# Two transformer blocks in one kernel: z read back at once, the delta rule's entry reordered, the first norm without rings

### What does this kernel compute?

```python
def first_block(...):
    h_res = jnp.concatenate([meta, x], axis=1)
    for l in range(DEPTH):
        h = rmsnorm(h_res, norm1_w[l])
        proj = h @ w_in[l]
        (q, k, v, z, b_raw, a_raw, sc_b, sc_c, sc_x, gate_a, gate_b) = jnp.split(proj, SPLIT_POINTS, axis=-1)
        o_dn = gated_deltanet_bidir(q, k, v, z, b_raw, a_raw, dn_conv_w[l], A_log[l], dt_bias[l], dn_norm_w[l])
        y_a = o_dn @ w_branch_dn[l]
        y_b = (sc_b * depthwise_conv_centred(sc_c * sc_x, sc_conv_w[l])) @ w_branch_sc[l]
        merged = jax.nn.sigmoid(gate_a) * y_a + jax.nn.sigmoid(gate_b) * y_b
        h_res = h_res + merged @ w_out[l]
        h2 = rmsnorm(h_res, norm2_w[l])
        gu = h2 @ w_gate_up[l]
        h_res = h_res + (jax.nn.silu(gu[..., :D_FF]) * gu[..., D_FF:]) @ w_down[l]
...
def gated_deltanet_bidir(q, k, v, z, ...):
...
    o = (o_fwd + o_bwd)[:, META_PAD:]
    o = o * lax.rsqrt(jnp.mean(o * o, axis=-1, keepdims=True) + RMS_EPS) * norm_w.astype(f32)
    o = o * jax.nn.silu(z.reshape(Bsz, L, DN_HEADS, DN_DV).astype(f32))
```

### Which lines change?

The first norm keeps eight squares and eight scaled tiles instead of two of each; DVE adds the squares, so PE sums once; three of the eight low parts are formed by DVE. The turning of the gates and their sums move one block later on PE, ACT and DVE. In the delta rule's entry ACT's second exponential comes a block sooner, DVE scales the head of m = 12 ahead of its first delta work, and the spread of step 1's decay, its rows and the subtraction move in the order. z comes back in one transfer, issued by ACT ahead of the gates. ACT's wait at the start of a segment for the last post goes, and its wait before each copy out asks for one post more.

```diff
+    z_again = place("z_again", [P, 8 * SEQ], F32, phase_at)
+    norm_sq = [place(f"norm_sq{m}", [P, T], F32, b_at + m * F) for m in range(KT)]
+    scaled = [place(f"scaled{m}", [P, T], F32, b_at + (KT + m) * F) for m in range(KT)]
...
 def products
-                pe.wait_ge(nlo, KT * fresh + kk + 3)
+                pe.wait_ge(nlo, KT * fresh + (KT + 2 if fresh == 0 else kk + 3))
 def act_segment
-        if posts:
-            act.wait_ge(post_done, before[name] + 2)
...
-                act.wait_ge(post_done, before[name] + j + 1)
+                act.wait_ge(post_done, j + (before[name] + 2))
...
+    def pe_norm(pe):
+        pe.wait_ge(nused, KT - 1)
         for h in range(2):
-            mm = pe.matmul(ps[:, 4 + h, 0:HT], ones[:, :], nsqr[u][:, h * HT:(h + 1) * HT],
-                           start=m == 0, stop=m == KT - 1)
+            mm = pe.matmul(ps[:, 4 + h, 0:HT], ones[:, :], norm_sq[0][:, h * HT:(h + 1) * HT], start=True, stop=True)
...
     def act_norm(act):
         for m in range(KT):
             if m % 2 == 0:
                 act.wait_ge(x_in[m // 2], 16)
-            norm_square(act, m, m % 2)
+            act.activation(norm_sq[m][:, :], tile_at(res, m), ACT.Square).then_inc(nsq, 1)
         norms["act"] += 1
+        split_hi(act, Blk(0, 0))
         act.wait_ge(nsum, norms["act"])
...
+    def dve_norm_total(dve):
+        for m in range(1, KT):
+            dve.drain()
+            dve.wait_ge(nsq, m + 1)
+            dve.tensor_tensor(norm_sq[0][:, :], norm_sq[0][:, :], norm_sq[m][:, :], ALU.add).then_inc(nused, 1)
...
+    LOWS_ON_DVE = 3
+    def low_part(e, m):
+        e.wait_ge(nhi, m + 1)
+        e.tensor_tensor(tile_at(xal, m), scaled[m][:, :], tile_at(xah, m).bitcast(F32), ALU.subtract
+                        ).then_inc(nlo, 1)
+    def dve_norm_apply(dve):
+        for m in range(KT):
+            dve.scalar_tensor_tensor(scaled[m][:, :], tile_at(res, m), gains[:, m:m + 1], rstd[:, :], ALU.mult,
+                                     ALU.mult).then_inc(nscaled, 1)
+        for m in range(LOWS_ON_DVE):
+            low_part(dve, m)
+    def act_norm_apply(act):
+        for m in range(KT):
+            act.wait_ge(nscaled, m + 1)
+            act.activation(tile_at(xah, m), scaled[m][:, :], ACT.Copy).then_inc(nhi, 1)
+    def pool_norm_apply(pool):
+        for m in range(LOWS_ON_DVE, KT):
+            low_part(pool, m)
...
 def pe_qkv                                     def act_qkv
-            if j == 6:                         -            if j == 7:
+            if j == 7:                         +            if j == 8:
                 pe_prep_turn(pe)                                act_prep_turned(act)
-            if j == 8:                         -            if j == 9:
+            if j == 9:                         +            if j == 10:
                 pe_prep_sums(pe)                                act_prep_sums(act)
 def dve_qkv
-            if j == 9:
+            if j == 10:
                 dve_prep_sums(dve)
...
-        for m in range(8, 12):
+        for m in range(8, 13):
             apply(m)
         next(steps)
-        for m in range(12, 16):
+        for m in range(13, 16):
             apply(m)
...
 def pe_delta
-            if t + 1 < STEPS:
+            if inner and t + 1 < STEPS:
                 each(spread_decay, t + 1)
...
                 each(turn_k, t)
+            if t == 0:
+                each(spread_decay, 1)
 def pool_delta
+            if t == 0:
+                each(decay_rows, 1)
             if t < STEPS:
                 each(decay_q, t)
...
-            if t + 1 < STEPS:
+            if 0 < t and t + 1 < STEPS:
                 each(decay_rows, t + 1)
 def act_delta
         each(decay_diff, 0)
-        yield
         act.drain()
         each(exp_diff, 0)
+        yield
         each(exp_decay, 0)
...
-            if t + 1 < STEPS:
+            if inner and t + 1 < STEPS:
                 each(decay_diff, t + 1)
...
                 each(k_tokens, t)
+            if t == 0:
+                each(decay_diff, 1)
 def dve_delta
+            if t == 1:
+                each(decayed_qk, 0)
             if ahead:
                 each(lower, t)
-            if inner:
+            if t > 1 and inner:
                 each(decayed_qk, t - 1)
 def act_gates
-            if 9 <= j <= 12:
-                for m in (2 * j - 18, 2 * j - 17):
-                    act.wait_ge(post_done, m + 1)
-                    act.dma_start(live_stage(m % 2), z_out[m]).then_inc(z_back[m % 2], 16)
 def dve_gates
-            dve.wait_ge(z_back[m % 2], 16 * (m // 2 + 1))
-            g = live_stage(m % 2)
+            dve.wait_ge(z_back, 16)
+            g = z_again[:, m * SEQ:(m + 1) * SEQ]
 def act_sc
-        act.wait_ge(post_done, before["sc"] + 2)
 ACT's program, after the delta rule, ahead of act_gates
+            for u in range(2):
+                act.wait_ge(z_stored[u], 16 * 4)
+            act.dma_start(z_again[:, :].rearrange("p (k t) -> p k t", t=SEQ), z_out.rearrange("k p t -> p k t")
+                          ).then_inc(z_back, 16)
```

More of the change, by code:

```diff
@@ L349, in build_program @@
     assert ri.pos[0] <= b_at + 2 * KT * F
-    nsqr = [place(f"nsqr{u}", [P, T], F32, a_at + u * F) for u in range(2)]
+    norm_sq = [place(f"norm_sq{m}", [P, T], F32, b_at + m * F) for m in range(KT)]
+    scaled = [place(f"scaled{m}", [P, T], F32, b_at + (KT + m) * F) for m in range(KT)]
     rq = region(phase_at + 17 * F)
@@ L399, in build_program @@
     d_cut, d_x0 = sem("blocks_cut"), sem("blocks_placed")
-    z_stored, z_back = both("z_stored"), both("z_back")
+    z_stored, z_back = both("z_stored"), sem("z_back")
     d_in, d_y, d_yout = map(sem, ("blocks_in", "blocks_inverted", "blocks_out"))
@@ L431, in build_program @@
     norms = {"pe": 0, "act": 0, "dve": 0}
-    applied = {"act": 0, "dve": 0, "pool": 0}
     phases = {"pe": 0, "act": 0, "dve": 0, "pool": 0}
@@ L699, in add_residual @@
         return post
-    def norm_sum(pe, m, u):
-        pe.wait_ge(nsq, m + (KT * norms["pe"] + 1))
+    def pe_norm(pe):
+        pe.wait_ge(nused, KT - 1)
         for h in range(2):
-            mm = pe.matmul(ps[:, 4 + h, 0:HT], ones[:, :], nsqr[u][:, h * HT:(h + 1) * HT],
-                           start=m == 0, stop=m == KT - 1)
[L708 to L712, removed]
+            mm = pe.matmul(ps[:, 4 + h, 0:HT], ones[:, :], norm_sq[0][:, h * HT:(h + 1) * HT], start=True, stop=True)
         norms["pe"] += 1
[L714 to L718, removed]
+        mm.then_inc(nsum, 1)
     def act_norm(act):
@@ L842, in dve_meta @@
         dve.tensor_reduce(total_g[:, 0:NMETA], meta_sq[:, :].rearrange("p (k t) -> p t k", t=NMETA), AX.X, ALU.add)
[L844 to L892, removed]
     def act_softplus(act, y):
@@ L964, in pe_qkv @@
                 sums(SUM_BLOCK[j] // 2)
-            if j == 6:
+            if j == 7:
                 pe_prep_turn(pe)
-            if j == 8:
+            if j == 9:
                 pe_prep_sums(pe)
@@ L1021, in act_qkv @@
                 silu(j - 2)
-            if j == 7:
+            if j == 8:
                 act_prep_turned(act)
-            if j == 9:
+            if j == 10:
                 act_prep_sums(act)
@@ L2945, in _ @@
         def _(pe):
-            for ring in (nused, hused):
-                pe.sem_inc(ring, 2)
+            pe.sem_inc(hused, 2)
             pe.wait_ge(prep_dve_ones, 1)
@@ L2989, in _ @@
             act_norm(act)
-            split_hi(act, Blk(0, 0))
-            act_norm_apply(act, xah)
+            act_norm_apply(act)
             loaded(act)
@@ L3040, in _ @@
             dve.drain().then_inc(prep_dve_ones, 1)
+            dve_norm_total(dve)
             dve.wait_ge(gains_in, 16 * len(scales))
-            for i in range(4):
-                dve.wait_ge(x_in[i], 16)
             dve.tensor_tensor(gmix[:, :], gains[:, 2 * KT:3 * KT], gains[:, 3 * KT:4 * KT], ALU.mult)
@@ L3047, in _ @@
             dve_norm(dve)
-            dve_norm_apply(dve, 0)
+            dve_norm_apply(dve)
             loaded(dve)
@@ L3090, in _ @@
             split_lo(pool, Blk(0, 0))
-            pool_norm_apply(pool, xah, xal)
+            pool_norm_apply(pool)
             loaded(pool)
```

### Where does the old version spend its time?

One profiled execution on the slowest core, in us unless ns is written; L12 is line 12 of the kernel. 1 busy time (PEld: TensorE's weight loads), 2 busy tenths in 40 slices (PEclk: granted clock), 3 DMA queues, 4 the chain that ended last, 5 costly groups with the idle time before them and its releaser, 6 DMA issues.

```text
span 2773.5 us, 47729 instructions
## 1 busy us (share of the span) xinstructions
PE 2620.6 (94%) x17707; PEld 2279.8 (82%) x17707; DVE 1407.5 (51%) x2080; ACT 988.1 (36%) x1809; POOL 1093.2 (39%) x564
## 2 busy tenths in 40 slices
PE   6998899998999999999898999999999999999998
PEld 5887798877987778887778679999999976777786
DVE  4765567614337642424778547245367234635532
ACT  4563434222222422223333763221233366422221
POOL 3333444333434444444437124444444311444443
PEclk8999999999999999999999999999999999999999
DMA  2222100123222222222211002222222200222222
GB/s 98 71 77 90 25 13 13 20 93 106 91 91 88 96 91 91 93 96 96 78 39 62 1 24 85 90 91 88 87 89 80 84 24 2 91 91 91 91 99 91
DMA packets 89092, 202.33 MB, mean 73 GB/s; under 512 B 36309, under 2 KB 38407, under 8 KB 88945
## 3 DMA queue, kind: packets, MB, share of 16 engines
q1 hardware_dynamic: 82844, 192.72, 21.5%
q10 hardware_dynamic: 6100, 7.58, 0.8%
HBM read 194.34 MB, written 5.92 MB: 72 GB/s over the span
## 4 chain that ended last, share of the span: by engine, by line
issue 55%; PE 18%; POOL 13%; DVE 6%; POOLq 3%; ACT 2%; DVEq 1%; ACTq 0%
POOL wl L514 12%; PE ps L550 8%; PE ps L1337 5%; POOLq L2466 2%; DVE work L2369 1%; DVE cout L1073 1%; DVE top L2366 1%; PE ps L1454 1%; PE ps L1453 1%; POOL xbl L2475 1%; PE ps L2122 1%; ACT dec L1592 0%; POOLq L130 0%; POOLq L2474 0%; ACT dec L1585 0%
## 5 line engine op out<-in xcount | busy, mean ns | idle before, releaser
L514 POOL TENSOR_TENSOR wl<-wraw,wh 128x1024 fp32r<-128x1024 f32 x353 | 878.4, 2489 | 1225.6 <-ACT wh L506 1225.6
L506 ACT ACTIVATE wh<-wraw 128x1024 fp32r<-128x1024 f32 x353 | 372.3, 1055 | 587.2 <-PE ps L550 481.7
L550 PE MATMUL ps<-xah,wh 128*128 128x264 f32 (+1 forms) x2672 | 505.3, 330 | 29.9 <-POOL wl L514 15.0
L550 PE MATMUL ps<-xah,wl 128*128 128x264 f32 (+1 forms) x2672 | 491.1, 324 | 0.0
L550 PE MATMUL ps<-xal,wh 128*128 128x264 f32 (+1 forms) x2672 | 487.8, 323 | 0.0
L550 PEld LDWEIGHTS ps<-xah,wh 128*128 128x128 f32 x2672 | 410.3, 191 | 83.6 <-issue 16.9
L550 PEld LDWEIGHTS ps<-xah,wl 128*128 128x128 f32 x2672 | 406.1, 190 | 41.2 <-issue 0.8
L550 PEld LDWEIGHTS ps<-xal,wh 128*128 128x128 f32 x2672 | 403.6, 189 | 40.7
L698 DVE TENSOR_TENSOR res<-res,stage 128x512 f32 (+3 forms) x112 | 81.9, 731 | 441.9 <-ACT stage L614 441.9
L550 PE MATMUL ps<-xbh,wh 128*128 128x264 f32 (+1 forms) x1392 | 273.4, 336 | 16.5 <-POOL wl L514 15.9
L550 PE MATMUL ps<-xbh,wl 128*128 128x264 f32 (+1 forms) x1392 | 270.1, 334 | 0.0
(11 more groups left out here) (378 smaller groups left out, 2949.7 us busy)
## 6 DMA issues: line engine op xcount, KB each, us to landing
wraw<-in_w SPq DMA_DIRECT2D x353, 512.0 KB, 3.2
res<-in_x SPq DMA_DIRECT2D x4, 528.0 KB, 5.6
z_out<-stage ACTq DMA_DIRECT2D x8, 256.0 KB, 2.1
res<-in_x ACTq DMA_DIRECT2D x1, 2048.0 KB, 7.9
stage<-z_out ACTq DMA_DIRECT2D x8, 256.0 KB, 2.6
out<-res SPq DMA_DIRECT2D x1, 2048.0 KB, 7.0
block_out<-yy SPq DMA_DIRECT2D x18, 56.0 KB
block_in<-mt SPq DMA_DIRECT2D x60, 8.0 KB
```

Of the source, the lines that this page charges most:

```text
L506: act.activation(wh[:, s * DM:(s + 1) * DM], wraw[:, s * DM:(s + 1) * DM], ACT.Copy).then_inc(hi_done, 1)
L514: pool.tensor_tensor(wl[:, s * DM:(s + 1) * DM], wraw[:, s * DM:(s + 1) * DM], wh[:, s * DM:(s + 1) * DM].bitcast(F32), ALU.subtract).then ...
L550: mm = pe.matmul(ps[:, 2 * s + h, 0:width], ws[:, s * DM + kk * P:s * DM + (kk + 1) * P], x[:, at:at + width], start=(h not in [o[0] for o ...
```

### What were the times without the change?

| | |
|---|---|
| time, median of 3 runs | 2771.14 us (2770.98 to 2774.56) |
| the profiled execution | 2775.23 us, span 2773.5 us |
| PE busy | 2620.6 us (94%) |
| DVE / ACT / POOL busy | 1407.5 / 988.1 / 1093.2 us |
| mean granted TensorE clock | 0.977 |
| weights: 353 loads of 512 KB | 3.2 us to landing |
| idle of PE at L550 put down to `wl` (L514) | 30.9 us, 22 times |

### What did the forecast say?

Matmuls were taken to set the pace nearly everywhere, so only TensorE's idle time could be won. Terms of 10 + 5 + 8 + 4 + 11 + 8 = 46 us gave a likeliest 2727 us, range 2716 to 2745.

### What happened to the run time?

The edit saved 1.6% of the run time.

| | before | changed |
|---|---|---|
| time, median of 4 runs | 2772.65 us (2770.98 to 2774.56) | 2729.45 us (2727.54 to 2730.98) |
| ratio to before, 95% interval | | 0.9844 (0.9827 to 0.9861) |
| the profiled execution's span | 2773.5 us | 2729.2 us |
| PE busy | 2620.6 us | 2599.9 us |
| span less PE busy | 152.9 us | 129.3 us |

A forecast was written before the change was run, and what follows sets the result against it.

The forecast's parts named there:

- First norm: First norm at kernel start: scaling starts some 2 us sooner, first block ends near 35.5 instead of 45.54 us; 10 us gained.
- Gate sums: Gate sums one block later: TensorE's 4.6 us wait for gdec goes; entered in the sum as 5 us.
- z and the delta rule's entry: Delta rule's entry: a 7.3 us wait, about 1 us of slow matmuls and a 4.4 us wait go; summed as 8 and 4.
- the 7.3 us wait: Delta rule's entry: TensorE waits for qkv's thirteenth head while VectorE is in the first delta step; scaling it first removes this.
- the reordered decay rows and spread: Delta rule's entry: decay rows before decayed q, transposes before spread, remove a 4.4 us wait; say 4 us.
- z in one transfer: Gates: ScalarE no longer holds weight roundings behind stores of z; stalls and slow matmuls there go, about 11 us.
- The two stalls of 3.6 us: Gates: a 3.58 us stall at 648 with slow matmuls, and two like it around the gates; about 11 us in all.
- Starts of segments: Segment starts: dropping ScalarE's wait returns 8 of the 22 us that TensorE waits for weights' low parts outside the gates.
- The stricter wait before each copy out: Copies out: strongest way to a slower kernel; 0.5 us on each of 112 blocks costs 56 us, giving 2781 us.

### Why was the prediction right, and where its terms were wrong?

The time was forecast at 2727 us with a range of 2716 to 2745 us, and 2729.45 us were measured, against 2772.65 us before (ratio 0.9844, 0.9827 to 0.9861). The claim was that only idle time of TensorE can be won, its matmuls being left as they are, and that the change takes several waits away. The waits did go, but the claim holds for about half of the gain: of the 44.3 us between the two traces, 23.6 us are idle time (152.9 to 129.3 us). Of the other 20.7 us, 7.2 us are the first norm's sum, which TensorE makes with 4 matmuls in place of 32, and 13.5 us are the same matmuls run less often at half the clock (mean granted clock 0.977 and 0.987). The main cause of the gain is that ScalarE, VectorE and GpSimd hand TensorE its data in time at five kinds of places; the waits ahead of the weights' blocks behind the first, for their low parts or for the data, fell from 31.5 to 16.8 us. The largest part by measurement is the wait at the starts of segments: with it alone put back the kernel took 2744.12 us.

The sum of 46 us came close partly by luck: several of its terms were off, and they offset each other.

- **First norm, 10 us forecast, 5.5 us found.** This step took the durations of the kernel before (0.73 us for a scaling, 1.28 us for a low on GpSimd) and let VectorE and GpSimd work side by side. They hold each other up. Eight scalings took 7.62 us and not 5.8; with all lows on VectorE and GpSimd out of the way they took 5.53 us. Both form lows at 1.8 us each where VectorE alone takes 0.70 us (measured with all eight lows on VectorE), and one of VectorE's adds took 2.67 us and not 0.71 beside GpSimd's rounding rest, which the change had moved there; so, with TensorE's sum of 2.10 us still behind the last add, scaling began at 24.76 us, 0.6 us later than before and not 2 us sooner. Nor was it idle time that was won: up to the second block TensorE's busy time fell from 21.05 to 13.12 us, and its idle time rose from 24.3 to 26.8 us. The last products of the block start at 37.66 us; with the lows on VectorE alone they start at 35.12 us. The Trainium skill says why, in "SBUF — State Buffer", section "SBUF: two separate sides": the two engines share a port pair as an exclusive lock, and an operation of VectorE with two SBUF inputs and one of GpSimd that reads SBUF do not run together. The trace agrees: the add of 2.67 us met a GpSimd operation of 2.72 us.
- **Gate sums, 5 us forecast, 8.5 us in that stretch.** The wait of 4.6 us went, as forecast. What was missing is the half clock behind it: before, the granted clock was 0.50 from 100.0 to 103.4 us, right after that wait. With the sums alone put back, eight matmuls took up to 2.13 us after a wait of 4.20 us and 1.14 us later, z began 7.3 us later than in four kernels that leave the sums alone, and the kernel took 2734.89 us.
- **z and the delta rule's entry, 12.3 us forecast, 11.2 us found, for a reason that was partly wrong.** The forecast gave the 7.3 us wait to the order in which VectorE scales the heads. With that order alone put back, the wait stayed away (1.09 us). With ScalarE's second exponential alone put back, VectorE stood for 6.11 us for it, TensorE for 4.24 us behind it, and the kernel took 2740.14 us; of that 4.6 us were lost at this place. VectorE was not busy with the delta rule ahead of the head; it stood 14.19 us in the kernel before, waiting for ScalarE, which came to the exponential only after TensorE's fourth block of z. The two edits guard the same wait: the earlier exponential takes it away, the reordered heads only move it on by one. They were not put back together, and the reordered decay rows and spread (4 us of the forecast) not at all; that wait of 4.4 us is gone in the trace.
- **z in one transfer, 11 us forecast, 5.5 us found.** The two stalls of 3.6 us and the slow matmuls behind them went; they returned with the old transfer, which alone put back gave 2733.70 us. What had held ScalarE ahead of its roundings was the wait for VectorE before each tile of z was read back, and not a store of z as the forecast had it. Two things were not seen. ScalarE now issues three transfers ahead of its first rounding in the gates, is held 5.4 us by them, and TensorE waits 3.05 us. And a third stall, of 1.34 us, which I had counted, is there with either transfer.
- **Starts of segments, 8 us forecast, 12.7 us in the traces, 14.7 us by the medians.** The mechanism was right. The term was mis-sized: it took 8 of the 22 us of such waits outside the gates, by guess and not row by row. The eight starts in the second half, with stalls of 0.74 to 1.21 us, alone returned 9.0 us (4.3 and 4.7); the first half gave 3.7 us, with the cost told next already taken off. With the wait alone put back, the trace took 13.0 us longer in the same three stretches.
- **The stricter wait before each copy out, named as the way to a slower kernel at 0.5 us on each of 112 blocks, costs that on seven of them.** ScalarE stands 481.8 us before these copies and not 450.4 us; its waits for TensorE there are the same 450.4 us, and the 31.3 us more are seven waits for VectorE, all in the projection of the second branch. VectorE needs longest for a block there, as one of its products takes 2.9 us beside GpSimd's rounding rest of 2.4 us. The copies come every 6.02 us where they came every 5.56 us, and the lead over the kernel before falls by 0.46 us at each block, 3.2 us in all. No run takes the stricter wait back alone, so what it costs at the end is not shown.
- **Two stretches that the change does not touch moved too:** the delta rule from its second inner step on gave 3.9 us, and the first attention took 2.9 us. Both go with the clock: the mean granted clock of the inner steps was 0.95 before and 0.98 after, that of the attention (172.41 and 175.26 us) 0.98 and 0.96, with the same matmuls. The attention took 172.3 to 172.6 us in all six kernels with an edit, so the 2.9 us belong to the one trace of the changed kernel and not to the change.

### What carries over to other kernels?

When the engine that sets the time stands still for another, follow the other back until you reach an engine that was busy: here VectorE looked busy with its own work ahead of the awaited head, and was itself waiting for ScalarE. What an engine does in its own program order (a wait for a buffer, the issue of a third transfer) holds up everything behind it, so the weights' rounding belongs ahead of anything that may wait. A stricter wait is free only while the work that it waits for fits into a block: where copy and finishing took 6.02 us and a block 5.56 us, it set the pace. And work that is split between VectorE and GpSimd to finish sooner is to be costed with both running: 1.8 us each here, against 0.70 us for VectorE alone.

### What was not expected of the hardware?

The granted clock decides as much as a wait does. The delta rule's steps from the second to the last inner one have the same matmuls in every one of these kernels, and PE stands idle in them for 17 to 20 us in each. The busy time and the granted clock of that stretch in three of them (columns: stretch, its length, busy time and count of PE, of PE's weight load, of VectorE, ScalarE and GpSimd, granted clock, DMA share, GB/s), first the kernel before, then the changed one, then the one with the second exponential put back:

```profile
337.16:559.53 222.37, 205.27 (x1996) 197.02 (x1997) 149.50 (x412) 81.60 (x221) 86.26 (x88) 0.95 0.10 15
```
```profile
312.07:529.23 217.16, 199.64 (x1996) 191.39 (x1997) 149.50 (x412) 81.37 (x221) 85.97 (x88) 0.98 0.10 16
```
```profile
317.80:541.57 223.77, 204.99 (x1997) 196.44 (x1997) 149.46 (x412) 81.59 (x221) 86.12 (x88) 0.95 0.10 15
```

The stretch took 222.37, 217.16 and 223.77 us, and 215.64 us with a mean clock of 0.99 in the kernel with the head of m = 12 put back: 8 us between the fastest and the slowest, all of it PE's busy time (204.99 and 196.58 us). So a change of up to some 8 us in this kernel can be hidden or doubled by how often its small matmuls meet the lower of the two clock levels (1.2 and 2.4 GHz), and is better read from the stretch in which it acts than from the whole time. Why the stretches fall as they do from one kernel to the next is not shown here. The Trainium skill, in "TensorE: Matmul & The Clock Gate", section "Part 1: The HAM clock gate", calls the effect variable from run to run; the four runs of the kernel with the head of m = 12 put back fit that: 2726.03 us at a mean granted clock of 0.989, and 2733.96 to 2736.44 us at 0.986.

Issuing a transfer can cost its engine much more than usual: the third of three in a row on ScalarE's queue took 3.10 us to issue, where the same transfer took 0.60 us as the second of two in the kernel before. In the other kernels that issue three it took 2.80 to 4.26 us, and the last was out 5.1 to 5.3 us after the first was begun in each. Whether the size of what was in flight or the number of transfers makes it was not tried.
